# The first branch and its projection weights as rounded pairs, projected in three passes

## Chip, core and metric

One NeuronCore of a Trainium2 chip runs the program. The metric is the device time of one execution in microseconds. The engines have queues of their own and are tied by semaphores: TensorE (PE in the rows; PEld is its weight load), VectorE (DVE), ScalarE (ACT), GpSimd (POOL) and SyncE (SP), which issues nearly all DMAs.

## What is computed

Two layers of a diffusion block on 256 latent tokens and 256 context tokens of width 1024. The second layer computes latent tokens only, apart from the keys and values of the context. What matters here is the merge: four mixers (pooling, differential attention, spatial gating, neighbourhood attention) give branches of width 512, each is projected to 1024, multiplied by a sigmoid gate and summed.

```python
def merge(branches, gates, w_br, w_out):
    B, T, _ = gates.shape
    br = jnp.stack(branches, axis=2)
    proj = jnp.einsum('btie,ied->btid', br, w_br)
    gsig = jax.nn.sigmoid(gates.reshape(B, T, N_BRANCH, D_MODEL))
    return jnp.sum(gsig * proj, axis=2) @ w_out
```

Each layer then runs an expert-choice mixture of 16 experts (three 1024 x 1024 matrices each), and the block ends with an RMSNorm. All data is float32. The first branch in the merge order is the pooling mixer: `y = d @ w_pool * scale`.

## The kernel before

**Stages.** Per layer: norm and modulation of the tokens; 36 chunks of the input projection (`w_units`, line 123), each a ring item of 128 x 1024 weights; the merge loop (`MERGE`); the output projection; router; expert packs that stream the expert weights through six places and a few added ones.

**Rounded pairs.** Most matmuls run in three passes (`three`, line 953): both operands are split into a high part, rounded to the type f32r, and a low part, the rest, also f32r; the products high x high, high x low and low x high are summed. The high part is made by ACT (`high`, whose instruction is line 1526; `projection_high`, 1710; `branch_high`, 1698), the low part by DVE (`low`, 1955; `projection_low`, 2282; `branch_low`, 2274). A chunk's pair lies in one of two buffers `wr`. DVE's low part waits for ACT's high part, and TensorE waits for the low part.

**Merge units.** There are 32 units n per layer, 8 for each branch. A unit has three events on TensorE, in this order: `gates 0` and `gates 1` (together one chunk of the gate projection in three passes) and `proj` (the branch projection, four steps over the 512 branch columns). ACT takes the tanh of the gates (line 1726) after `gates 1` and then rounds the chunk for unit n+2 (1526). DVE multiplies gate and projection (2316), and then makes that chunk's low part (1955). For the first branch (n < `SPLIT` = 8) the projection is a plain f32 matmul from the ring slot and the unrounded branch (tile names `ring_par` and `arena`). For the other branches it is three passes from `arena_r`/`nab_r` tiles, and the pair of weights for unit n+1 is made at the end of unit n, in two buffers used in turn.

**Attention slots.** The first 16 units also carry attention: slots of scores (line 945, `arena`), maximum (DVE 2251), exponentials (ACT 1671), normalisation (DVE 2224 to 2228, or 2233 and 2235), transposes (TensorE 1182), a copy (ACT 1683 or DVE 2259) and the product with the values. `unit_events` spreads a unit's slots over its three events: with one slot it stands behind `proj`; with two, behind `gates 0` and `proj`; with three, behind each. Layer 0 has 38 slots in 16 units, layer 1 has 22. Slot i does the scores of block i and the transposes of block i-1, so the exponentials and the normalisation of block i-1 run between two slots. The order on every engine is the order in which the code is written; no scheduler moves anything.

**Places.** `spare` (4096 columns) holds sums of modulation weights while the input projection runs (`weighted`), one of the added expert places later (`xspace[2]`), and nothing in the merge's first units of layer 0. `load_items` feeds the ring of six slots in order; `EARLY_LOADS` names the merge units at which expert loads of four pieces are put between ring items.

Of the kernel before, what the change touches and what calls it, by code (L numbers as in the profile page):

```python
# [29 lines left out]
EARLY_LOADS = (((20, 8),), ((1, 8), (6, 5), (17, 2), (21, 9), (26, 0)))  # L30
# [244 lines left out]
def build(nc, A, out):  # L275
# [7 lines left out]
    with ctx:  # L283
# [35 lines left out]
        lgT, shT = selp[:, 0:128], selp[:, 128:256]  # L319
        spare = sb("spare", [128, 4 * D])  # L320
# [31 lines left out]
        split_hi = {2: 4, 1: 5, 3: 4}  # L352
        br_hi_of = [{i: arena_r[:, u, :].rearrange("p (k t) -> p k t", k=4) for i, u in split_hi.items()},
# [3 lines left out]
        br_lo_of = {i: arena_r[:, i, :].rearrange("p (k t) -> p k t", k=4) for i in split_hi}  # L357
# [42 lines left out]
        def weighted(l, a, s):  # L400


            if a < 3:
                place_ = a if l else 2 * (a % 2) + s
                return spare[:, place_ * D:(place_ + 1) * D]
            if a == 4 and s == 1:
                return nab_all[:, 2 * D:3 * D]
            first = 2 * s if a == 3 else 4
            return work[:, first:first + 2, :].rearrange("p a b -> p (a b)")
# [153 lines left out]
        wbr_hi = signal("wbr_hi", NM - SPLIT, NM - SPLIT)  # L563
        wbr_lo = signal("wbr_lo", NM - SPLIT, NM - SPLIT)
# [102 lines left out]
        def branch_items(n):  # L667

            if n < SPLIT - 2:
                return [n]  # L670
            return [n, n + 1] if n == SPLIT - 2 else [m for m in (n + 1,) if m < NM]

        def wbr(n):

            return (wbr_early if n < HALF else wbr_late)[:, n % 2, :, :]
# [11 lines left out]
        for l in range(L):  # L687
# [4 lines left out]
            for u in MERGE[l]:  # L692
                item("chunk", l, NW + u["n"] + 2, w_lo.at(l, NW + u["n"] + 3))
                for n in branch_items(u["n"]):
                    item("br", l, n, projs.at(l, n + 1) if n < SPLIT else wbr_lo.at(l, n - SPLIT + 1))
# [67 lines left out]
        def _(sync):  # L763
# [76 lines left out]
            for l in range(L):  # L840
# [26 lines left out]
                def load_extra(n, pieces=1, c=0):  # L867
# [9 lines left out]
                    elif e == 2:  # L877
                        sync.wait_ge(*mod_total.at(l, 3))
# [64 lines left out]
        def _(pe):  # L943
# [114 lines left out]
            for l in range(L):  # L1058
# [8 lines left out]
                def free(bank):  # L1067
                    if bank in held:
                        o = held[bank]
                        pe.wait_ge(*own(o, w_act, w_dve).at(l, o["nth"]))  # L1070

# [161 lines left out]
                for u in MERGE[l]:  # L1233
                    n, j, v = u["n"], NW + u["n"], u["v"]
                    mod_work(l, PLAN_N, n)
                    for what, arg in unit_events(u):
# [11 lines left out]
                        elif what == "proj":  # L1248
                            if n:
                                pe.wait_ge(*gated.at(l, n))  # L1250
                            b = MERGE_ORDER[u["p"]]
                            if n < SPLIT:
                                br = take(("br", l, n))
                            else:
                                pe.wait_ge(*wbr_lo.at(l, n - SPLIT + 1))
                                pe.wait_ge(*branch_lo.at(l, 4 * u["p"]))
                            for k in range(4):
                                c = slice(k * 128, (k + 1) * 128)
                                if n < SPLIT:
                                    i = mm(PS[:, 6, 0:tok], br[:, c], branches[:, b, k, 0:tok], k == 0, k == 3)  # L1260
                                else:
                                    i = three(PS[:, 6, 0:tok], wbr(n)[:, 0, c], wbr(n)[:, 1, c],
                                              br_hi_of[l][b][:, k, 0:tok], br_lo_of[b][:, k, 0:tok], k == 0, k == 3, False)
# [247 lines left out]
        def _(act):  # L1511
# [80 lines left out]
            for l in range(L):  # L1592
# [13 lines left out]
                for u in units:  # L1606
# [8 lines left out]
                    if u["kind"] == "pool":  # L1615
                        g = u["g"]
                        act.wait_ge(*aux_sum.at(l, n_aux))
                        nc.scalar.activation(region["pz"][:, g, 0:tok], bank[:, 0:tok], ACT.Copy,
# [82 lines left out]
                def projection_high(n):  # L1701
# [5 lines left out]
                    if n >= SPLIT + 2:  # L1707
                        act.wait_ge(*projs.at(l, n - 1))
                    act.wait_ge(*pv.at(l, nb // 2 if n < HALF else nb))
                    nc.scalar.activation(wbr(n)[:, 0, :], ring[:, slot, 0:512], ACT.Copy).then_inc(wbr_hi.sem, 1)  # L1710

                for u in MERGE[l]:
# [4 lines left out]
                    for e, (what, arg) in enumerate(unit_events(u)):  # L1717
# [4 lines left out]
                        elif what == "gates" and arg == 1:  # L1722
# [217 lines left out]
        def _(dve):  # L1940
# [17 lines left out]
            def accumulate(l, a, k):  # L1958
# [6 lines left out]
                if l == 0 and k == 0 and a == 2:  # L1965
# [147 lines left out]
            for l in range(L):  # L2113
# [30 lines left out]
                for u in units:  # L2144
# [7 lines left out]
                    n_aux += u["kind"] in AUX  # L2152
                    if u.get("by") == "dve":
# [123 lines left out]
                def projection_low(n):  # L2277
# [3 lines left out]
                    dve.wait_ge(*wbr_hi.at(l, n - SPLIT + 1))  # L2281
# [12 lines left out]
                for u in MERGE[l]:  # L2294
# [6 lines left out]
                    for e, ((what, arg), after) in enumerate(zip(events, events[1:] + [(None, None)])):  # L2301
# [28 lines left out]
                    if n >= SPLIT:  # L2330
# [277 lines left out]
```

## Time and profile before

| | us |
|---|---|
| median of 3 runs | 1996.17 |
| the runs | 1995.66 to 1997.66 |
| profiled execution | 1995.39 |
| its span, first to last instruction | 1993.6 |

| engine | busy us | share |
|---|---|---|
| TensorE | 1841.6 | 92% |
| DVE | 815.9 | 41% |
| ACT | 441.8 | 22% |
| GpSimd | 114.4 | 6% |

The share is an average over very different stages. The mixers take roughly 40 to 650 us and 1140 to 1520 us; the two expert stages lie behind them, with the DMA rate near 428 GB/s. In layer 0 units 0 to 7 lie between about 252 and 367 us, in layer 1 between about 1297 and 1368 us. The chain that ended last is 69% TensorE, 22% DMA and 4% DVE.

### The profile page before, as it was taken

How to read it: one execution, taken by the hardware profiler on the slowest of the kernel's cores; microseconds unless marked ns; L12 is line 12 of the kernel's file. 1: busy time of each engine (PE TensorE's matmuls, PEld its weight loads, DVE VectorE, ACT ScalarE, POOL GpSimd, SP SyncE). 2: the span in 40 equal slices, each digit the busy share in tenths (PEclk: the TensorE clock that was granted, in tenths of full speed). 3: DMA queues.
4: the chain of work that ended last, by engine and by line, in shares of the span. 5: the costliest groups of instructions: out<-in, count | busy, mean ns of one | idle time of the engine just before them, and what ended most of it. 6: DMA issues, size and time to landing. Idle time of an engine off the chain costs nothing.

```text
span 1993.6 us, 26913 instructions
## 1 busy us (share of the span) xinstructions
PE 1841.6 (92%) x11196; PEld 1088.7 (55%) x11196; DVE 815.9 (41%) x1249; ACT 441.8 (22%) x774; POOL 114.4 (6%) x135
## 2 busy tenths in 40 slices
PE   7999999999999999999898899999999988888786
PEld 4888766677888432233222488877897222222222
DVE  3666655665854322222211468567656010101001
ACT  3312244443222200000000342344443000000000
POOL 1080000000000000000000033000000000000000
PEclk9999999999999999999999899999999999999999
DMA  9525411113747899999999666643578999999997
GB/s 365 189 98 176 134 67 51 53 64 116 249 147 285 354 393 427 430 427 429 428 429 428 256 206 223 210 149 106 177 277 338 375 428 427 429 427 429 428 428 295
DMA packets 79662, 565.55 MB, mean 284 GB/s; under 512 B 8952, under 2 KB 9104, under 8 KB 54736
## 3 DMA queue, kind: packets, MB, share of 16 engines
q1 hardware_dynamic: 78512, 557.72, 70.8%
q0 software_dynamic: 512, 4.40, 0.6%
q10 hardware_dynamic: 544, 2.10, 0.3%
q8 instruction: 69, 1.13, 0.2%
q14 instruction: 25, 0.20, 0.0%
HBM read 563.11 MB, written 1.07 MB: 283 GB/s over the span
## 4 chain that ended last, share of the span: by engine, by line
PE 69%; DMA 22%; DVE 4%; issue 2%; ACT 1%; SPq 1%; POOL 0%; DVEq 0%; ACTq 0%
PE PS L945 44%; PE PS L1445 19%; DMA e_h<-in_moe_w 11%; DMA arena<-in_moe_w 9%; DMA e_wr<-in_moe_w 2%; PE PS L1388 2%; PE PS L1182 1%; DMA ring_par<-in_w_mod 1%; PE PS L1204 1%; PE PS L1000 1%; PE PS L1032 0%; PE PS L1415 0%; DVE small L2251 0%; SPq L865 0%; DVE hTr L2044 0%
## 5 line engine op out<-in xcount | busy, mean ns | idle before, releaser
L945 PE MATMUL PS<-hTr,wr 128*128 128x512 f32 (+1 forms) x2688 | 515.6, 348 | 3.5 <-DVE hTr L2044 2.2
L945 PEld LDWEIGHTS PS<-hTr,wr 128*128 128x128 f32 x2688 | 426.9, 190 | 69.5 <-issue 7.9
L1445 PE MATMUL PS<-arena 128*32 128x512 f32 x1200 | 257.6, 617 | 30.1 <-DMA e_wr<-in_moe_w 14.6
L1445 PE MATMUL PS<-e_h,arena 128*32 128x512 f32 x1088 | 245.8, 620 | 28.8 <-DMA e_h<-in_moe_w 14.3
L1955 DVE TENSOR_TENSOR wr<-ring_par,wr 128x1024 fp32r<-128x1024 f32 x150 | 187.4, 1249 | 151.5 <-ACT wr L1526 151.0
L1526 ACT ACTIVATE wr<-ring_par 128x1024 fp32r<-128x1024 f32 x151 | 159.5, 1056 | 298.5 <-PE PS L945 276.1
L1445 PE MATMUL PS<-arena,nab 128*32 128x512 f32 x1088 | 195.1, 599 | 11.3 <-DMA arena<-in_moe_w 8.6
L1445 PE MATMUL PS<-e_wr,arena 128*32 128x512 f32 x656 | 188.6, 605 | 12.7 <-DMA e_h<-in_moe_w 12.0
L945 PE MATMUL PS<-wr,hTr 128*128 128x512 f32 x816 | 188.6, 391 | 0.0
L2466 DVE TENSOR_TENSOR x_work<-x_work,PS 128x512 f32<-128x512 f32 x72 | 45.7, 683 | 345.2 <-PE PS L945 345.2
L945 PEld LDWEIGHTS PS<-wr,hTr 128*128 128x128 f32 x816 | 152.0, 188 | 33.1 <-issue 0.9
L1445 PEld LDWEIGHTS PS<-arena 128*32 128x32 f32 x1200 | 66.3, 113 | 171.4 <-issue 152.6
L1445 PEld LDWEIGHTS PS<-e_h,arena 128*32 128x32 f32 x1088 | 65.9, 114 | 130.0 <-issue 114.1
L1797 ACT ACTIVATE arena<-PS 128x512 f32<-128x512 f32 x24 | 13.0, 594 | 471.6 <-PE PS L1445 471.6
L1445 PEld LDWEIGHTS PS<-arena,nab 128*32 128x32 f32 x1088 | 53.2, 111 | 105.4 <-issue 99.6
L2493 DVE TENSOR_TENSOR nab<-PS,arena 128x512 f32<-128x512 f32 x24 | 15.5, 686 | 219.5 <-PE PS L1445 219.5
L1445 PEld LDWEIGHTS PS<-e_wr,arena 128*32 128x32 f32 x656 | 49.8, 111 | 80.7 <-issue 80.7
L1445 PE MATMUL PS<-e_h,nab 128*32 128x512 f32 x352 | 82.9, 625 | 9.3 <-DMA e_h<-in_moe_w 8.7
L1671 ACT ACTIVATE x_work<-PS,small 128x512 f32<-128x512 f32 (+1 forms) x96 | 58.3, 613 | 117.2 <-DVE small L2251 117.2
L2316 DVE SCALAR_TENSOR_TENSOR x_work<-x_work,PS 128x512 f32<-128x512 f32 (+1 forms) x56 | 32.1, 573 | 119.0 <-PE PS L945 118.8
L1976 DVE SCALAR_TENSOR_TENSOR spare<-ring_par,cond,spare 128x1024 f32<-128x1024 f32 x63 | 80.1, 1299 | 1.3
L2481 DVE TENSOR_TENSOR arena<-arena,PS 128x512 f32<-128x512 f32 x24 | 15.4, 684 | 148.4 <-PE PS L1445 148.4
(225 smaller groups left out, 1782.2 us busy)
## 6 DMA issues: line engine op xcount, KB each, us to landing
arena<-in_moe_w SPq DMA_DIRECT2D x89, 2048.0 KB, 17.3
e_h<-in_moe_w SPq DMA_DIRECT2D x57, 2048.0 KB, 17.3
ring_par<-in_w_in SPq DMA_DIRECT2D x136, 512.0 KB, 3.5
e_wr<-in_moe_w SPq DMA_DIRECT2D x30, 2048.0 KB, 17.2
ring_par<-in_w_mod SPq DMA_DIRECT2D x92, 512.0 KB, 4.5
ring_par<-in_w_br SPq DMA_DIRECT2D x64, 256.0 KB, 3.5
ring_par<-in_w_out SPq DMA_DIRECT2D x16, 512.0 KB, 3.8
ring_par<-in_moe_w SPq DMA_DIRECT2D x4, 2048.0 KB, 12.6
```

What stands on the lines that cost most here:

```text
L945: return nc.tensor.matmul(o, a, b, start=first, stop=last)
L1000: i = nc.tensor.matmul(dst, stationary, src, start=first, stop=last, tile_position=(0, 32 * j), skip_group_check=True)
L1182: i = nc.tensor.transpose(PS[:, 2 + u["t"] % 2, kt * 128:(kt + 1) * 128], p_t[:, b % 2, u["a"], kt * 128:(kt + 1) * 128], ident)
L1204: i = nc.tensor.matmul(PS[64 * u["a"]:64 * u["a"] + 64, 4, c], region["nv"][:, m0 + kt, f:f + 64], at[:, u["t"] % 2, keys], start=(kt == 0 ...
L1388: ins = nc.tensor.matmul(PS[s * W:(s + 1) * W, 6 + h, :], selp[:, m * W:(m + 1) * W], xn[:, at_tile(m), h * 512:(h + 1) * 512], start=(j = ...
L1445: ins = nc.tensor.matmul(PS[r:r + CAP, bank + h, :], src[:, k, r:r + CAP], space[:, kk * D + h * 512:kk * D + (h + 1) * 512], start=(k == ...
L1526: nc.scalar.activation(wr[:, j % 2, 0, :], ring[:, slot, :], ACT.Copy).then_inc(w_hi.sem, 1)
L1671: ins = nc.scalar.activation(p_t[:, i_ % 2, a, 0:nk], PS[:, a, 0:nk], ACT.Exp, bias=nmx[:, i_ % 2, a:a + 1], accum_out=rs[:, i_ % 2, a:a + 1])
L1955: nc.vector.tensor_tensor(wr[:, j % 2, 1, :], ring[:, slot, :], wr[:, j % 2, 0, :].bitcast(f32), ALU.subtract).then_inc(w_lo.sem, 1)
L1976: i = nc.vector.scalar_tensor_tensor(out=o, in0=ring[:, slot, :], scalar=c, in1=o, op0=ALU.mult, op1=ALU.add)
L2316: nc.vector.scalar_tensor_tensor(out=dst, in0=sgt[:, n % 2, 0:tok], scalar=1.0, in1=PS[:, 6, 0:tok], op0=ALU.add, op1=ALU.mult)\
L2466: nc.vector.tensor_tensor(xs_, xs_, PS[:, comb_bank(l, j, h) + s, :], ALU.add)\
```

## The change

The first branch gets the form of the others. ACT writes the pooling mixer's output rounded into the upper half of `spare` (`pool_hi`) instead of its old place, and DVE makes the low part from the same PSUM bank, with the signal `pool_lo`; the bank is free only after that. The projection weights of units 0 to 7 are split into a pair in the lower half of `spare` (`wbr_first`, two buffers), and TensorE projects in three passes. The pair for unit 0 is made within unit 0 (between `gates 1` and `proj`), that for unit n+1 at the end of unit n. Ring items for the weights come one unit earlier. In layer 1 the sums of modulation weights use two places instead of three, and the expert that took `spare` at units 1 to 4 is loaded at units 10 to 13, once projection 8 is done.

```diff
-EARLY_LOADS = (((20, 8),), ((1, 8), (6, 5), (17, 2), (21, 9), (26, 0)))
+EARLY_LOADS = (((20, 8),), ((6, 5), (10, 8), (17, 2), (21, 9), (26, 0)))
...
+        pool_hi = spare_r[:, 2048:4096].rearrange("p (k t) -> p k t", k=4)
...
+        for by_branch in br_hi_of:
+            by_branch[0] = pool_hi
+        br_lo_of = {i: arena_r[:, i, :].rearrange("p (k t) -> p k t", k=4) for i in range(NBR)}
+        wbr_first = spare_r[:, 0:2048].rearrange("p (a b c) -> p a b c", a=2, b=2)
...
-                place_ = a if l else 2 * (a % 2) + s
+                place_ = a % 2 if l else 2 * (a % 2) + s
...
-            if n < SPLIT - 2:
-                return [n]
-            return [n, n + 1] if n == SPLIT - 2 else [m for m in (n + 1,) if m < NM]
+            return [0, 1] if n == 0 else [m for m in (n + 1,) if m < NM]
...
-                    item("br", l, n, projs.at(l, n + 1) if n < SPLIT else wbr_lo.at(l, n - SPLIT + 1))
+                    item("br", l, n, wbr_lo.at(l, n + 1))
...
-                        sync.wait_ge(*mod_total.at(l, 3))
+                        sync.wait_ge(*projs.at(l, SPLIT))
...
+                        if o["kind"] == "pool":
+                            pe.wait_ge(*pool_lo.at(l, o["g"] + 1))
...
+                            pe.wait_ge(*wbr_lo.at(l, n + 1))
                             if n < SPLIT:
-                                br = take(("br", l, n))
+                                pe.wait_ge(*pool_lo.at(l, 4))
...
                             for k in range(4):
                                 c = slice(k * 128, (k + 1) * 128)
-                                if n < SPLIT:
-                                    i = mm(PS[:, 6, 0:tok], br[:, c], branches[:, b, k, 0:tok], k == 0, k == 3)
-                                else:
-                                    i = three(PS[:, 6, 0:tok], wbr(n)[:, 0, c], wbr(n)[:, 1, c],
-                                              br_hi_of[l][b][:, k, 0:tok], br_lo_of[b][:, k, 0:tok], k == 0, k == 3, False)
+                                i = three(PS[:, 6, 0:tok], wbr(n)[:, 0, c], wbr(n)[:, 1, c],
+                                          br_hi_of[l][b][:, k, 0:tok], br_lo_of[b][:, k, 0:tok], k == 0, k == 3, False)
...
+                        act.wait_ge(*mod_total.at(l, 2))
+                        nc.scalar.activation(pool_hi[:, g, 0:tok], bank[:, 0:tok], ACT.Copy,
...
-                    if n >= SPLIT + 2:
+                    if n >= 2 and n not in (SPLIT, SPLIT + 1):
                         act.wait_ge(*projs.at(l, n - 1))
-                    act.wait_ge(*pv.at(l, nb // 2 if n < HALF else nb))
+                    if n < SPLIT:
+                        act.wait_ge(*mod_total.at(l, 3))
+                    if n >= SPLIT:
+                        act.wait_ge(*pv.at(l, nb // 2 if n < HALF else nb))
...
-                            if n == SPLIT - 1:
-                                projection_high(SPLIT)
-                    if n >= SPLIT:
+                            if n in (0, SPLIT - 1):
+                                projection_high(n + n % 2)
+                    if n != SPLIT - 1:
                         projection_high(n + 1)
...
+                    if u["kind"] == "pool":
+                        g = u["g"]
+                        dve.wait_ge(*w_act.at(l, u["nth"]))
+                        nc.vector.scalar_tensor_tensor(out=br_lo_of[0][:, g, 0:tok], in0=PS[:, u["bank"], 0:tok],
+                                                       scalar=par[:, P_PSC + g:P_PSC + g + 1],
+                                                       in1=pool_hi[:, g, 0:tok].bitcast(f32), op0=ALU.mult,
+                                                       op1=ALU.subtract).then_inc(pool_lo.sem, 1)
...
+                        elif what == "gates" and arg == 1 and n == 0:
+                            projection_low(0)
...
-                    if n >= SPLIT:
+                    if n != SPLIT - 1:
                         projection_low(n + 1)
```

ACT's queue around unit 0 of layer 0, before. L1671 are exponentials, L1726 is the tanh of the gates, L1526 the rounding of the next gate chunk, L1683 the copy of transposed probabilities:

```order
L1671 ACT_TABLE_LOAD
L1671 ACTIVATE x_work,small<-PS,small 128x512 x2
L1726 ACTIVATE x_work<-PS 128x512
L1526 ACTIVATE wr<-ring_par 128x1024
L1671 ACTIVATE x_work,small<-PS,small 128x512 x2
L1683 ACTIVATE x_work<-PS 128x512
```

The same piece after; the line numbers have moved (1671 is 1676, 1726 is 1734, 1526 is 1530, 1683 is 1688), and L1718 is the high part of projection weights:

```order
L1676 ACT_TABLE_LOAD
L1676 ACTIVATE x_work,small<-PS,small 128x512 x2
L1734 ACTIVATE x_work<-PS 128x512
L1530 ACTIVATE wr<-ring_par 128x1024
L1718 ACTIVATE spare_r<-ring_par 128x512
L1676 ACTIVATE x_work,small<-PS,small 128x512 x2
L1688 ACTIVATE x_work<-PS 128x512
L1718 ACTIVATE spare_r<-ring_par 128x512
```

The weights of unit 0 are rounded behind the tanh and the chunk of unit 2, those of unit 1 behind the last slot's copy.

DVE's queue at the border of units 0 and 1 in layer 0, before. L2251 is a slot's maximum, L2224 to L2228 the normalisation of a block, L2316 gate times projection, L1955 the low part of a gate chunk:

```order
L2251 TENSOR_REDUCE small<-PS 128x2
L2224 RECIPROCAL small<-small 128x2
L2225 TENSOR_TENSOR small<-small 128x1
L2226 TENSOR_SCALAR x_work<-x_work,small 128x512
L2228 SCALAR_TENSOR_TENSOR x_work<-x_work,small 128x512
L2316 SCALAR_TENSOR_TENSOR x_work<-x_work,PS 128x512
L2251 TENSOR_REDUCE small<-PS 128x2
L1955 TENSOR_TENSOR wr<-ring_par,wr 128x1024
L2224 RECIPROCAL small<-small 128x2
```

And after (2251 is 2266, 2224 is 2239, 2316 is 2333, 1955 is 1963; L2297 is the low part of projection weights):

```order
L2266 TENSOR_REDUCE small<-PS 128x2
L2297 TENSOR_TENSOR spare_r<-ring_par,spare_r 128x512
L2239 RECIPROCAL small<-small 128x2
L2240 TENSOR_TENSOR small<-small 128x1
L2241 TENSOR_SCALAR x_work<-x_work,small 128x512
L2243 SCALAR_TENSOR_TENSOR x_work<-x_work,small 128x512
L2333 SCALAR_TENSOR_TENSOR x_work<-x_work,PS 128x512
L2266 TENSOR_REDUCE small<-PS 128x2
L1963 TENSOR_TENSOR wr<-ring_par,wr 128x1024
L2297 TENSOR_TENSOR spare_r<-ring_par,spare_r 128x512
L2239 RECIPROCAL small<-small 128x2
```

A low part stands ahead of each reciprocal that follows a unit's end, and one more ahead of the first.

## Rows read from the trace of the kernel before

**Rows 1.** Stretches of 100 us: window, length, busy us per engine, granted clock, DMA share, GB/s.
```profile
300.00:400.00 100.00, 94.25 (x493) 63.43 (x492) 59.59 (x112) 41.73 (x103) 3.93 (x3) 1.00 0.15 51
...
1300.00:1400.00 100.00, 92.22 (x663) 73.78 (x662) 70.61 (x120) 50.73 (x112) 2.95 (x2) 1.00 0.35 121
```

**Rows 2.** Timeline, TensorE, layer 0: start, length, projections and what follows them.
```profile
315.74 3.60 PE L945 MATMUL PS<-arena,ring_par 128*128 128x512 f32 x8
...
319.27 0.70 PE L945 MATMUL PS<-arena 64*128 64x256 f32 x4
...
379.12 2.91 PE L945 MATMUL PS<-arena_r 128*128 128x512 f32 x12
381.96 1.13 PE L945 MATMUL PS<-arena 64*128 64x512 f32 x4
```

**Rows 3.** Timeline, TensorE, layer 1: projections and what follows them.
```profile
1323.23 1.89 PE L945 MATMUL PS<-arena,ring_par 128*128 128x256 f32 x8
...
1325.05 1.13 PE L945 MATMUL PS<-arena 64*128 64x512 f32 x4
...
1391.82 1.59 PE L945 MATMUL PS<-arena_r 128*128 128x256 f32 x12
...
1393.34 1.13 PE L945 MATMUL PS<-arena 64*128 64x512 f32 x4
```

**Rows 4.** Timeline, unit 0 of layer 0 and of layer 1.
```profile
258.28 3.60 PE L945 MATMUL PS<-arena,ring_par 128*128 128x512 f32 x8
...
258.48 0.60 ACT L1726 ACTIVATE x_work<-PS 128x512 f32<-128x512 f32 x1 [0.25 <-PE PS L945]
...
258.98 1.05 ACT L1526 ACTIVATE wr<-ring_par 128x1024 fp32r<-128x1024 f32 x1
...
1300.53 1.89 PE L945 MATMUL PS<-arena,ring_par 128*128 128x256 f32 x8
...
1301.00 1.05 ACT L1526 ACTIVATE wr<-ring_par 128x1024 fp32r<-128x1024 f32 x1
```

**Rows 5.** Groups by line: count, busy us, mean ns; rounding of projection weights.
```profile
L1710 ACT ACTIVATE arena_r<-ring_par 128x512 fp32r<-128x512 f32 x16 | 10.1, 633 | 0.0
...
L2282 DVE TENSOR_TENSOR arena_r<-ring_par,arena_r 128x512 fp32r<-128x512 f32 x16 | 11.0, 689 | 5.2 <-ACT arena_r L1710 5.2
```

**Rows 6.** Timeline, layer 0, slot 1 and the transposes of slot 2.
```profile
265.59 0.59 ACT L1683 ACTIVATE x_work<-PS 128x512 f32<-128x512 f32 x1
265.73 0.17 DVE L2224 RECIPROCAL small<-small 128x2 f32<-128x2 f32 x1 [0.38 <-ACT x_work L1671]
...
266.64 0.75 DVE L2228 SCALAR_TENSOR_TENSOR x_work<-x_work,small 128x512 f32<-128x512 f32 x1
...
268.27 0.60 PE L1182 MATMUL PS<-cst,x_work 128*128 128x128 f32 x4
```

**Rows 7.** Timeline, borders of units 2 and 3 (layer 0), 1 and 2 (layer 1).
```profile
297.34 0.75 DVE L2228 SCALAR_TENSOR_TENSOR x_work<-x_work,small 128x512 f32<-128x512 f32 x1
...
299.51 0.60 PE L1182 MATMUL PS<-cst,x_work 128*128 128x128 f32 x4
...
1313.02 0.75 DVE L2228 SCALAR_TENSOR_TENSOR x_work<-x_work,small 128x512 f32<-128x512 f32 x1
...
1314.18 0.60 PE L1182 MATMUL PS<-cst,x_work 128*128 128x128 f32 x4
```

**Rows 8.** Timeline, ACT, roundings of the second branch in unit 7, both layers.
```profile
349.70 1.16 ACT L1698 ACTIVATE arena_r<-arena 128x512 fp32r<-128x512 f32 x2
...
1356.73 0.73 ACT L1698 ACTIVATE arena_r<-arena 128x256 fp32r<-128x256 f32 x2
```

**Rows 9.** Timeline, TensorE, layer 1's expert stage; then a stretch as in group 1.
```profile
1614.00 8.76 PE L1445 MATMUL PS<-e_h,nab 128*32 128x512 f32 x32 [2.99 <-DMA e_h<-in_moe_w]
...
1937.01 7.06 PE L1445 MATMUL PS<-e_h,arena 128*32 128x512 f32 x32 [1.90 <-DMA e_h<-in_moe_w]
...
1614.00:1619.00 5.00, 5.00 (x16) 1.56 (x18) 0.00 (x0) 0.00 (x0) 0.00 (x0) 0.66 1.01 429
```

More of the change, by code:

```diff
@@ L319, in build @@
         lgT, shT = selp[:, 0:128], selp[:, 128:256]
+        with ExitStack() as first_branch:
+            spare_r = sb("spare_r", [128, 4 * D], f32r, first_branch)
         spare = sb("spare", [128, 4 * D])
@@ L356, in build @@
                      3: x_work_r[:, 4 * D + 4 * 512:4 * D + 6 * 512].rearrange("p (k t) -> p k t", k=4)}]
-        br_lo_of = {i: arena_r[:, i, :].rearrange("p (k t) -> p k t", k=4) for i in split_hi}
+        for by_branch in br_hi_of:
+            by_branch[0] = pool_hi
+        br_lo_of = {i: arena_r[:, i, :].rearrange("p (k t) -> p k t", k=4) for i in range(NBR)}
+        wbr_first = spare_r[:, 0:2048].rearrange("p (a b c) -> p a b c", a=2, b=2)
         wbr_early = arena_r[:, 6, :].rearrange("p (a b c) -> p a b c", a=2, b=2)
@@ L562, in build @@
         branch_lo = signal("branch_lo", 12, 12)
-        wbr_hi = signal("wbr_hi", NM - SPLIT, NM - SPLIT)
-        wbr_lo = signal("wbr_lo", NM - SPLIT, NM - SPLIT)
+        pool_lo = signal("pool_lo", 4, 4)
+        wbr_hi = signal("wbr_hi", NM, NM)
+        wbr_lo = signal("wbr_lo", NM, NM)
         m_hi = signal("m_hi", KD, KD)
@@ L667, in branch_items @@
         def branch_items(n):
-            if n < SPLIT - 2:
-                return [n]
-            return [n, n + 1] if n == SPLIT - 2 else [m for m in (n + 1,) if m < NM]
+            return [0, 1] if n == 0 else [m for m in (n + 1,) if m < NM]
         def wbr(n):
-            return (wbr_early if n < HALF else wbr_late)[:, n % 2, :, :]
+            return (wbr_first if n < SPLIT else wbr_early if n < HALF else wbr_late)[:, n % 2, :, :]
         def mod_item(l, n, k):
@@ L1251, in _ @@
                             b = MERGE_ORDER[u["p"]]
+                            pe.wait_ge(*wbr_lo.at(l, n + 1))
                             if n < SPLIT:
-                                br = take(("br", l, n))
+                                pe.wait_ge(*pool_lo.at(l, 4))
                             else:
-                                pe.wait_ge(*wbr_lo.at(l, n - SPLIT + 1))
                                 pe.wait_ge(*branch_lo.at(l, 4 * u["p"]))
@@ L1617, in _ @@
                         act.wait_ge(*aux_sum.at(l, n_aux))
-                        nc.scalar.activation(region["pz"][:, g, 0:tok], bank[:, 0:tok], ACT.Copy,
+                        act.wait_ge(*mod_total.at(l, 2))
+                        nc.scalar.activation(pool_hi[:, g, 0:tok], bank[:, 0:tok], ACT.Copy,
                                              scale=par[:, P_PSC + g:P_PSC + g + 1]).then_inc(w_act.sem, 1)
@@ L1964, in accumulate @@
                     dve.wait_ge(extra_used, sum(EXTRA[:l]))
-                if l == 0 and k == 0 and a == 2:
+                if k == 0 and a == 2:
                     dve.wait_ge(*mod_total.at(l, 1))
@@ L2280, in projection_low @@
                     slot, _ = item_at["br", l, n]
-                    dve.wait_ge(*wbr_hi.at(l, n - SPLIT + 1))
+                    dve.wait_ge(*wbr_hi.at(l, n + 1))
                     nc.vector.tensor_tensor(wbr(n)[:, 1, :], ring[:, slot, 0:512], wbr(n)[:, 0, :].bitcast(f32),
```

## The prediction

> **What bounds the kernel now.** I read the table of stretches first. In the mixer stretches [rows 1] TensorE is busy 94% and 92% of 100 us while the DMA share is 0.15 and 0.35; the expert stages that follow load weights at the full DMA rate, from places that the end of each mixer frees. So what the mixer gains or loses moves the end by about the same amount, once per layer. The changed work sits in the first 8 of 32 merge units of each mixer, between attention slots. TensorE works through its queue in order, but it is closely fed by ScalarE (ACT) and VectorE (DVE) there, so I then read the timeline at each unit's border. A TensorE saving counts only where no such feed ends last.
>
> **What it removes.** In layer 0 a projection in plain f32 starts at 315.74 and the next work at 319.27: 3.53 us. The three-pass form of the same shape, already used by later units, goes from 379.12 to 381.96: 2.84 us [rows 2]. That is 0.69 us a unit. In layer 1 it is 1323.23 to 1325.05 (1.82) against 1391.82 to 1393.34 (1.52): 0.30 us a unit [rows 3]. All 16 together give 8 x 0.69 + 8 x 0.30 = 7.9 us at most.
>
> The Trainium skill (FP8 and Floating Point Precision, TensorE Precision Notes) says that true FP32 takes four passes through the array. Three passes instead of four would be an estimated 25% off, 0.88 and 0.46 us a unit, or 10.7 us in all, and the sum below would be 2.3 us lower; the trace's three-pass units are slower than that, and the measured spacing decides.
>
> **What it adds, first: a bubble in unit 0 of each layer.** Unit 0 runs its second half of gates and then its projection at once: the projection starts at 258.28, the gates' tanh on ACT only at 258.48, and ACT's rounding of the next gate chunk (L1526) at 258.98, 1.05 us long [rows 4]. In the changed order the high part of the first projection's weights is queued on ACT behind both, and DVE's low part behind that, and TensorE's projection waits for it. ACT takes a next instruction about 0.1 us before the end of one, so: high part at 258.98 + 0.94 = 259.92, 0.63 long; low part at 260.58, 0.69 long [rows 5]; TensorE at 261.3. Against 258.28 that is 3.04, and 0.08 more for starting from idle: 3.1 us. In layer 1: gates end 1300.53, rounding 1301.00 [rows 4], high 1301.94, low 1302.60, TensorE 1303.3, and again 0.08: 2.9 us. Both 6.0 us. Nothing covers them: the order on TensorE has nothing between gates and projection.
>
> **Second: one more link at each unit's border.** Every unit's end now holds one ACT rounding (0.63) and one DVE rounding (0.69) for the next unit [rows 5], ahead of DVE's normalisation of the last slot's probabilities. In slot 1 of layer 0, ACT's copy starts at 265.59 and DVE's reciprocal at 265.73. Changed: high at 266.09, low at 266.75, reciprocal at 267.36, so 1.63 us later; the normalisation that ended at 266.64 + 0.75 = 267.39 ends at 269.02, and the transposes of 268.27 start at 269.08: 0.8 us lost [rows 6]. The same 1.63 us against the slack of each border:
> - layer 0, units 1 to 2, 3 to 4, 4 to 5 and 5 to 6: the timeline shows more slack than that, or a wait for GpSimd that covers it. Nothing.
> - unit 2 to 3: the normalisation ends at 297.34 + 0.75 = 298.09, transposes at 299.51 [rows 7], which a shorter projection would put at 298.82: they come at 299.78, so 0.96 lost.
> - unit 6 to 7: the extra high part goes ahead of the two L1698 roundings at 349.70 [rows 8] and pushes the score chain by its 0.63. Behind it unit 7 waits for ACT and DVE, so that unit's 0.69 is not gained.
> - layer 1, unit 0 to 1: no copy in between, the border gets 1.14 and loses 0.23, and the 0.30 of unit 1 goes with it. Unit 1 to 2: DVE ends at 1313.02 + 0.75 = 1313.77, the transposes start at 1314.18 [rows 7]; with 1.63 they come at 1315.47: 1.29 lost. Unit 6 to 7: the two L1698 at 1356.73 [rows 8] move, the normalisation behind them had no slack: 0.84, and unit 7's 0.30 is not gained. Others have slack.
>
> Layer 0: 3.1 + 0.8 + 0.96 + 0.63 - 7 x 0.69 = +0.66 us. Layer 1: 2.9 + 0.23 + 1.29 + 0.84 - 6 x 0.30 = +3.46 us. Together +4.1 us. Each of the six border waits lies between 0 and the whole 1.63; they sum to 4.75, bounds 0 and 9.8. I take the worked values, since each comes from the times at its own border.
>
> **Third: edits at nothing.** The first branch's low part (4 DVE instructions per layer, the nearest row 0.69 us [rows 5]) stands in the projection stage, between chunk matmuls during which DVE waits for ACT's rounding anyway. If that cover were gone it would be at most 8 x 0.69 = 5.5 us. The added expert place in layer 1 loads at units 10 to 13 instead of 1 to 4, four pieces of 512 KB on SP's queue between ring items, in a stretch whose DMA share is 0.35 [rows 1]; projection 8, for which SP now waits, is done when it gets there. The ring's items are loaded some three units ahead, and one more projection item before chunk 3 does not change who is waited for.
>
> **The clock.** In layer 1's expert stage twelve runs of 32 matmuls stand behind an idle of 1.90 to 2.99 us, the first at 1614.00, the last at 1937.01. Eight of them took 8.4 to 8.8 us, as the first (8.76), and four 7.06, as the last [rows 9]. Over the first 5 us of the first one the mean granted clock was 0.66 [rows 9]: it stood at 1.2 GHz for most of 4 us and then at 2.4. The fall costs 8.76 - 7.06 = 1.7 us each time. The two bubbles are idles of the same length (2.8 to 3.0 us) in stretches that now run at 1.00 [rows 1]. I take one fall of two: +1.7 us. None happens with a chance of about 1 in 9, both with 4 in 9.
>
> The Trainium skill (TensorE: Matmul & The Clock Gate, Part 1) says the clock is halved after TensorE was idle, and that the point varies from run to run because the monitor runs freely. The trace agrees (8 of 12). By the rule alone each bubble may cost the fall or not, and the sum is +4.1 to +7.5.
>
> **Sum.** +4.1 + 1.7 = +5.8 us. Against the profiled execution (1995.39 us, span 1993.6) that is 2001.2; the median of the runs is 0.8 us above it, so 1996.17 + 5.8 = **2002.0 us**, 0.3% slower. A measurement of this kernel can tell about 0.2% (4 us) from no change.
>
> **Rivals.**
> - *The border waits do not arise* and the savings count in full: DVE often idles before its reciprocal, and if ACT ran the extra rounding in its own idle time the link would hide there. Then 6.0 - 7.9 = -1.9 us, with one clock fall -0.2, with two +1.5: 1994.3 to 1997.7, within 0.2%. Against it: the order places both roundings ahead of the reciprocal at every border. Chance 0.17.
> - *Not slower: the first weights are ready in time.* The high part of unit 0 needs only a loaded ring item and the third modulation sum, both long there; queued ahead of the gates' tanh it would end before 258.28 and 1300.53, and from that point there is no bubble and no clock fall. Then +4.1 - 6.0 = -1.9: 1994.3; without the border waits too -7.9: 1988.3, which is faster. The order of ACT says otherwise. Chance 0.06, half of it faster.
> - *DVE and ACT become the bound of the eight units.* If each of 14 borders costs its whole 1.63, 6.0 + 22.8 - 7.9 = +20.9: 2017. Against it: the slack at half of them. Chance 0.03.
> - *The late expert place collides.* If its 2 MB came when DMA is full, at the rate of rows 9 it would cost 4.9 us more: about 2007. Against it: the DMA share of 0.35. Chance 0.03.
>
> **How the numbers follow.** My case has 0.71: 2002.0, from 2000.3 (no fall) to 2003.7 (two falls), each give or take 1.7 us for the border waits. About 0.04 of it ends under 0.2%. The range 1998.6 to 2005.4 holds that case and cuts the rivals off on both sides. Faster 0.03, within 0.2% 0.17 + 0.03 + 0.04 = 0.24, slower 0.73.
>
> **What would show it.** In the profile after: a TensorE idle of about 2.9 us before the first three-pass projection in each layer, ended by DVE's rounding into `spare_r`; projections of 2.84 and 1.52 us; the second transposes of layer 0 and those of unit 2 in layer 1 waiting for DVE by 0.8 and 1.3 us; the granted clock at 0.5 for some 3 us behind one or both bubbles; layer 0's mixer about even, layer 1's some 3.5 us longer; the expert stages the same length. I would be wrong if the bubbles are under 2 us, or if transposes do not wait.

## The result and the profile after

| | before | after |
|---|---|---|
| median, us | 1996.17 | 2005.52 |
| runs | 1994.25 to 1997.66 | 2004.55 to 2009.56 |
| span of the profiled execution | 1993.6 | 2002.9 |

The ratio is 1.0051, 95% interval 1.004 to 1.0063: 9.4 us slower. I had forecast 2002.0 and a range up to 2005.4, so the direction was right, the size was not, and the time lies just above the range. A second series gave 2005.2 against 1996.17 (ratio 1.0044, 1.003 to 1.0058), so the size belongs to the change.

To see where the time is, I cut each execution at five starts of ACT's rounding of a gate chunk (line 1530 after, 1526 before), the same instruction in every kernel. In the kernel before these starts are at 251.79, 357.35, 638.33, 1297.90, 1363.23 and 1516.03 us. The first and the fourth stretch are the first branch's eight units, up to unit 7's gates.

| stretch, us | layer 0, first 8 units | layer 0, later units | layer 0's experts and layer 1's projection | layer 1, first 8 units | layer 1, later units |
|---|---|---|---|---|---|
| before | 105.56 | 280.98 | 659.57 | 65.33 | 152.80 |
| after | 108.07 | 281.00 | 658.85 | 72.83 | 152.80 |
| after, second profile | 107.79 | 280.99 | 659.34 | 74.12 | 153.25 |

Layer 0 loses 2.5 us and layer 1 loses 7.5 us, both where the changed code is. The middle stretch gives 0.7 us back; over all twelve profiles of this study it lies between 658.0 and 662.1 whatever was edited. The scatter arises in layer 0's expert stage: between the after profile and the longest one (662.1) the whole 3.2 us come about between 641 and 1133 us, and from there to 1300 us the two run together to 0.1 us. So the 0.7 us are scatter. The stretches as in [rows 1] show it too (window, length, busy us of PE, PEld, DVE, ACT, POOL, then granted clock, DMA share, GB/s):

```profile
300.00:400.00 100.00, 92.33 (x508) 67.43 (x506) 62.97 (x120) 46.03 (x111) 3.93 (x3) 1.00 0.18 56
1300.00:1400.00 100.00, 86.11 (x639) 69.75 (x639) 68.88 (x115) 49.53 (x107) 2.95 (x2) 0.98 0.36 122
```

TensorE's busy time in layer 1's stretch fell from 92.22 to 86.11 us: it waits more. The clock is no longer 1.00.

**The bubbles.** The timeline of unit 0, layer 0, answering [rows 4] and [rows 5] (start, length, engine, line, what it writes and reads; in brackets the idle before it and what ended it):

```profile
255.44 3.03 PE L950 MATMUL PS<-hTr,wr 128*128 128x512 f32 x12
...
258.50 0.60 ACT L1734 ACTIVATE x_work<-PS 128x512 f32<-128x512 f32 x1 [0.24 <-PE PS L950]
259.00 1.05 ACT L1530 ACTIVATE wr<-ring_par 128x1024 fp32r<-128x1024 f32 x1
259.94 0.62 ACT L1718 ACTIVATE spare_r<-ring_par 128x512 fp32r<-128x512 f32 x1
260.59 0.69 DVE L2297 TENSOR_TENSOR spare_r<-ring_par,spare_r 128x512 fp32r<-128x512 f32 x1 [3.81 <-ACT spare_r L1718]
...
261.34 0.50 PE L950 MATMUL PS<-spare_r 128*128 128x512 f32 x1 [2.88 <-DVE spare_r L2297]
```

Gates end, then tanh, chunk, high part and low part follow in a chain, and TensorE waits 2.88 us for its end. In layer 1 the same wait is 2.66 us. The clock right behind both, in 3 us each:

```profile
261.34:264.34 3.00, 3.00 (x8) 2.42 (x9) 1.42 (x4) 0.00 (x0) 0.00 (x0) 0.60 0.00 0
1305.50:1308.50 3.00, 3.00 (x14) 2.42 (x16) 0.42 (x1) 0.52 (x1) 0.00 (x0) 0.65 0.00 0
```

A mean of 0.60 and 0.65 says that TensorE stood at the lower of its two levels, 1.2 GHz (a granted clock of 0.5), for most of the 3 us. The first projection of layer 0 therefore takes from 261.34 to 265.88 us, 4.54, where the next one takes 2.87 (276.39 to 279.26).

**The borders.** The second transposes of layer 0 and those of unit 2 in layer 1, for [rows 6] and [rows 7], wait for DVE's normalisation:

```profile
273.13 0.66 PE L1189 MATMUL PS<-cst,x_work 128*128 128x128 f32 x4 [0.62 <-DVE x_work L2243]
...
1322.64 0.66 PE L1189 MATMUL PS<-cst,x_work 128*128 128x128 f32 x4 [1.09 <-DVE x_work L2243]
```

**What I had not listed.** Layer 1, from the end of the projection stage to unit 4:

```profile
1299.01 0.48 DVE L2164 SCALAR_TENSOR_TENSOR arena_r<-PS,ring_par,spare_r 128x256 fp32r<-128x256 f32 x1
1299.71 2.93 PEld L950 LDWEIGHTS PS<-hTr,wr 128*128 128x128 f32 x24 [0.27 <-issue]
...
1313.02 0.69 DVE L2297 TENSOR_TENSOR spare_r<-ring_par,spare_r 128x512 fp32r<-128x512 f32 x1 [0.90 <-ACT spare_r L1718]
...
1313.82 0.36 PE L950 MATMUL PS<-spare_r 128*128 128x256 f32 x1 [0.95 <-issue]
...
1331.99 0.36 PE L950 MATMUL PS<-spare_r 128*128 128x256 f32 x1 [0.38 <-issue]
```

The first two rows: DVE's low part of the last quarter of the pooling branch ends at 1299.49, and only then do unit 0's gates start (the word "issue" names no releaser; the order of the program has a wait for that low part there). The third and fourth row: in unit 1 the gates are over and the projection waits 0.95 us. By the order of the program it waits for its own weights, and DVE's low part of them ends at 1313.71. Units 3, 4 and 6 wait in the same way, 0.38, 0.19 and 0.19 us. The table of waits (who waited for whom, us in total, times, longest) adds the four up in its second row; in the third are two waits for the normalisation, the 1.09 of above and one of 0.41 that the kernel before has too:

```profile
PE PS L950 <- DVE spare_r L2297: 2.7, 1, 2.7
PE PS L950 <- issue: 1.7, 4, 1.0
...
PE PS L1189 <- DVE x_work L2243: 1.5, 2, 1.1
```

### The profile page after: what moved, and what is told of

It reads as the page before. It is cut to its first block, busy times and chain, and to the rows that moved or that the text cites. A ratio compares the mean times of both kernels' runs of the same rounds, so it can differ in the third digit from the quotient of the medians.

```text
span 2002.9 us, 27110 instructions
## 1 busy us (share of the span) xinstructions
PE 1834.9 (92%) x11260; PEld 1098.7 (55%) x11260; DVE 829.8 (41%) x1273; ACT 449.8 (22%) x790; POOL 114.7 (6%) x135
## 4 chain that ended last, share of the span: by engine, by line
PE 67%; DMA 23%; DVE 5%; issue 2%; ACT 2%; SPq 1%; POOL 0%; DVEq 0%; ACTq 0%
PE PS L950 43%; PE PS L1449 18%; DMA e_h<-in_moe_w 17%; DMA arena<-in_moe_w 4%; DMA e_wr<-in_moe_w 2%; PE PS L1392 1%; PE PS L1189 1%; PE PS L1211 1%; PE PS L1005 1%; DVE small L2266 1%; DMA ring_par<-in_w_mod 1%; ACT x_work L1676 0%; PE PS L1037 0%; SPq L870 0%; PE PS L1419 0%
```

## Experiments

Theory A: TensorE waits for the pairs because of where they stand in ACT's and DVE's queues, and the idle of the bubbles brings the clock down. The rivals: the clock falls have another cause (B for the filled bubble), or the added roundings load ACT and DVE so much that the chain of the slots moves wherever they stand (B and D). Each experiment is cut like the table above; the differences in text are against the changed kernel unless it says otherwise. "Before" is measured again next to each group of runs (1996.17, 1997.0 and 1996.71 us), and each run is compared with the one beside it.

### The first pair early

```diff
+                if l in (0, 1):
+                    projection_high(0)
                 for u in MERGE[l]:
...
+                if l in (0, 1):
+                    projection_low(0)
                 for u in MERGE[l]:
```

(The two calls inside unit 0 are gone.)

> The changed kernel with one step moved: in both layers the pair of unit 0 is rounded ahead of the merge loop (ACT right behind its last copy of the projection stage, DVE behind its last low part there) instead of behind the tanh and the chunk of unit 2. Theory A (the order of ACT's and DVE's queues makes the two bubbles, and each bubble the fall of the clock behind it): no idle before either first projection, granted clock 1.00 behind it, and the stretch from unit 0's gates to unit 1's gates becomes shorter than before the change by 0.69 us in layer 0 and by 0 to 0.3 in layer 1. Against the changed kernel that is 4.08 + 0.69 = 4.8 us and 4.42 + 0.30 less up to 0.33 for the gates of unit 0 = 4.4 us, together 9.2: 1996.3 us, the same as before the change. Theory B (the clock falls have nothing to do with the bubbles, or ACT and DVE can't make the pair there without holding up the gates): only the idle goes, 2.88 + 2.66 = 5.5 us: 2000.0, or less goes.

Measured: 1997.47 against 1997.0 us (ratio 1.0005, 0.9996 to 1.0014). Of theory A's 9.2 us, 8.9 came back: the loss went from 9.4 to 0.5 us, which can't be told from none. In the timeline of layer 0 the pair lies in idle time of both engines, and the projection starts with no idle; the granted clock over its first 3 us is 1.00:

```profile
253.32 0.62 ACT L1718 ACTIVATE spare_r<-ring_par 128x512 fp32r<-128x512 f32 x1
...
254.45 0.68 DVE L2299 TENSOR_TENSOR spare_r<-ring_par,spare_r 128x512 fp32r<-128x512 f32 x1
...
258.36 0.39 PE L950 MATMUL PS<-spare_r 128*128 128x512 f32 x1
```

The first eight units take 103.37 us in layer 0 (-4.7, as expected) and 68.52 in layer 1 (-4.3). Behind them, in layer 0, this profile loses 2.9 us that the changed one does not: an idle of 2.65 us at 370.72, which every kernel here has, was followed this time by half the clock. The same 3 us in this kernel and, at its place, in the kernel before:

```profile
370.72:373.72 3.00, 3.00 (x8) 1.19 (x8) 0.48 (x2) 0.69 (x1) 0.00 (x0) 0.50 0.00 0
```
```profile
372.81:375.81 3.00, 3.00 (x27) 1.90 (x28) 1.72 (x4) 0.69 (x1) 0.00 (x0) 1.00 0.01 3
```

### The bubble filled

```diff
+                            if n == 0:
+                                for _ in range((12, 20)[l]):
+                                    mm(PS[:, 6, 0:tok], tokens_of(l, 0, 0, 0, 128), tokens_of(l, 0, 0, 0, tok), True, True)
                             pe.wait_ge(*wbr_lo.at(l, n + 1))
```

> The changed kernel, and in each layer TensorE runs matmuls that nobody reads (12 of 128x512 in layer 0, 20 of 128x256 in layer 1, of the type f32r) between unit 0's gates and its projection, where it waits for the pair. The wait stays, and only the idle goes. Theory A (the clock falls because of the idle): granted clock 1.00 behind both, and the two falls of 1.7 and 1.6 us don't come: 2002.2 us. Theory B (the falls come from elsewhere, or cost nothing in the end): 2005.5, granted clock again 0.5 to 0.6 behind the first projections.

Measured: 2005.22 against 1997.0 us (ratio 1.0038, 1.0024 to 1.0052). The projection starts 0.1 us later than in the changed kernel, 261.44 for 261.34, behind matmuls and 0.16 us of idle, and the clock stays:

```profile
258.40 2.88 PE L950 MATMUL PS<-hTr 128*128 128x512 f32 x12
261.44 0.50 PE L950 MATMUL PS<-spare_r 128*128 128x512 f32 x1 [0.16 <-DVE spare_r L2302]
```
```profile
261.44:264.44 3.00, 3.00 (x14) 2.20 (x14) 1.42 (x4) 0.00 (x0) 0.00 (x0) 1.00 0.00 0
1307.27:1310.27 3.00, 3.00 (x18) 2.11 (x19) 0.62 (x2) 0.52 (x1) 0.00 (x0) 1.00 0.02 5
```

The first eight units take 106.53 and 71.54 us, 1.54 and 1.29 less. One profile alone could be luck, since such idles go without a fall too. But six profiles of this study have no bubble ahead of the first projections (this one and the five of the kernels with the first pair early), and in all twelve places the clock is 1.00; with a bubble it fell in five places of six. So theory A holds for the mechanism: the falls come with the idle. The total I had expected, 2002.2, did not come. In the profiled run (2005.45 us) the middle stretch took 662.06 us, the longest of all, which takes 3.2 us back; for the four runs without a profile nothing shows where the gain went. The interval holds both the 3 us gained and no gain at all, so the total decides nothing here.

### The first high part ahead of the chunk

```diff
+                            if n == 0:
+                                projection_high(0)
                             if n < NM - 1:
                                 high(l, NW + n + 2)
-                            if n in (0, SPLIT - 1):
-                                projection_high(n + n % 2)
+                            if n == SPLIT - 1:
+                                projection_high(SPLIT)
```

> The changed kernel with the high part of unit 0's weights queued on ACT between the tanh and the chunk of unit 2, not behind the chunk. Both bubbles lose the chunk's rounding: 2.88 - 0.94 = 1.9 us in layer 0, 2.66 - 0.94 = 1.7 us in layer 1. Theory A (a shorter idle brings the fall less often, as in layer 1's expert stage, where idles of 1.9 us went without one): no fall in either layer or in one, 2005.5 less 1.9 less 1.6 to 3.3: 2000.3 to 2002. Theory B (any idle of some us there brings the fall): both falls stay, 2003.6.

Measured: 2002.91 against 1996.17 us (ratio 1.0032, 1.002 to 1.0044), 2.6 us less than the changed kernel. Both bubbles shrank by one chunk's rounding, to 1.93 and 1.72 us. Behind the first the clock fell, behind the second it did not:

```profile
260.63:263.63 3.00, 3.00 (x9) 2.39 (x10) 1.41 (x4) 0.16 (x1) 0.00 (x0) 0.64 0.00 0
1308.47:1311.47 3.00, 3.00 (x18) 2.10 (x19) 0.62 (x2) 1.45 (x2) 0.00 (x0) 1.00 0.02 7
```

The eight units give 0.96 us in layer 0 (the bubble alone) and 2.42 in layer 1 (the bubble and a fall of 1.5). This is theory A's "in one" in the trace. The total lies between the two theories (2002.0 with one fall by A, 2003.6 by B) and doesn't decide. One profile can't give a chance for a given length, and none is claimed.

### The changed kernel again

No edit.

> The changed kernel once more, with a second profile. Both theories: the two bubbles of 2.88 and 2.66 us and the same waits at the borders to 0.1 us, since they follow from the queues. Theory A (the falls behind the bubbles are as good as sure): granted clock 0.5 to 0.7 in the 3 us behind both again, 2005.5. Theory B (a fall comes in about 2 of 3 such idles, as I forecast): at least one missing in about half of the profiles, 1.6 us less each.

Measured: 2005.2 us, idles of 2.87 and 2.66 us, and both falls again (0.53 and 0.52 in the 3 us behind them). Over all twelve profiles of this study the two mixers have 30 idles of 1.7 us or more, and 17 of them were followed by the lower clock; of the four bubbles of the changed kernel in its two profiles it was four of four. That is more than my 2 in 3, but four cases don't refute it (at 2 in 3 all four fall with a chance of 0.2), so A and B stay open. The second profile differs from the first by 1.3 us in layer 1's first eight units, behind an idle of 1.21 us at 1347.51 where the clock was 0.85 over 3 us.

### The pairs inside the units

As the first pair early, and for units 1 to 7:

```diff
+                        elif what == "proj" and n < SPLIT - 1:
+                            projection_high(n + 1)
...
+                            if n < SPLIT - 1:
+                                projection_low(n + 1)
                             dve.wait_ge(*sigs.at(l, n + 1))
```

(The calls at the unit's end stay for the later units only.)

> As first_pair_early, and the pairs of units 1 to 7 are rounded inside the unit ahead of them: ACT's high part behind the tanh and the chunk (or behind the middle slot, where there are three), DVE's low part ahead of its wait for the projection, not at the unit's end behind the last slot. Theory A: the waits at the borders (layer 0: 0.8, 0.9 and 0.5 us; layer 1: 0.96, 1.3, 0.3, 0.1 and 0.8) go too, and all 16 projections give back their 0.69 and 0.30 us: 7.9 us under the kernel before, less 0.3 for a wait for the branch's low part in layer 1: 1988.6, 0.4% faster than before the change, and 17 us under the changed kernel. Theory B (the added roundings load ACT and DVE so much that the slots' chain moves wherever they stand): between 1994 and 2000, with transposes still waiting for DVE in the eight units.

Measured: 1992.18 against 1997.0 us (ratio 0.9979, 0.997 to 0.9988). That is 4.8 us faster than before the change, where theory A had 7.6. Layer 0 did what theory A said: 101.21 us, 4.35 less than before the change, the border waits gone but for 0.17 us. Layer 1 took 65.05, only 0.28 less than before the change. There DVE's order in unit 1 is:

```profile
1304.71 0.69 DVE L2301 TENSOR_TENSOR spare_r<-ring_par,spare_r 128x512 fp32r<-128x512 f32 x1
...
1305.32 0.42 DVE L2341 SCALAR_TENSOR_TENSOR arena<-x_work,PS 128x256 f32<-128x256 f32 x1
...
1305.90 1.23 DVE L2270 TENSOR_REDUCE small<-PS 128x2 f32<-128x1024 f32 x1 [0.16 <-DVE arena L2341]
...
1308.66 1.13 PE L950 MATMUL PS<-arena 64*128 64x512 f32 x4 [1.38 <-ACT x_work L1676]
```

The low part pushes gate times projection, that pushes the maximum, and the scores wait 1.38 us for exponentials. So in layer 1 theory B had half a point: the place that is free in layer 0 isn't there. Twelve gate matmuls take 1.68 us here and 3.00 in layer 0, and the low part takes 0.69 in both.

Another 1.0 us of theory A's sum can't be gained in this way: unit 7's 0.69 and 0.30. The stretches that hold unit 7's projection are as long as in the kernel before (280.99 and 152.81 us for 280.98 and 152.80), because the wait behind that projection grows by what it gives: in layer 0 the scores wait 0.94 us for exponentials where it was 0.29, in layer 1 the product with the values waits 2.55 us for DVE where it was 2.27.

### The low part at the unit's end in layer 1

Against the kernel of the section before, on DVE (in layer 1 the call at the unit's end comes back for all units):

```diff
-                            if n < SPLIT - 1:
+                            if l == 0 and n < SPLIT - 1:
                                 projection_low(n + 1)
```

> As pairs_inside_units, with one difference in layer 1: DVE's low part of the next unit's weights stands behind the low part of the chunk at the unit's end, while ACT's high part stays inside the unit. Theory C (in pairs_inside_units layer 1 gained only 0.65 us of some 2.4, because DVE's low part stood ahead of gate times projection and of the slot's maximum: scores waited 1.38 us for exponentials where it was 0.79): there DVE waits for the exponentials anyway, 0.4 us at most are lost at a border, and layer 1 gains another 0.8 to 1.5 us: about 5.5 to 6 us under the kernel before. Theory D (DVE is the bound of these units, its 0.69 us costs wherever it stands): no gain against pairs_inside_units, transposes wait for DVE instead of the scores.

Measured: 1991.2 against 1996.17 us (ratio 0.9975, 0.9966 to 0.9984). Layer 1's eight units take 64.01 us, 1.04 less than with the low part inside and 1.32 less than before the change; layer 0 is unchanged at 101.19. (By this cut the section before had gained 0.28 us in layer 1, not the 0.65 of the expectation.) The totals of the two kernels, 1.0 us apart, can't be told from each other, but the stretch and the waits can: theory C holds for layer 1. The whole gain, 5.0 us, is a little under its 5.5 to 6. The projections of units 1, 3, 4 and 6, which had waited 0.95, 0.38, 0.19 and 0.19 us in the changed kernel, start here with no idle ahead of them, so it was their own pairs that they had waited for. The low part now runs while ACT computes exponentials, and the scores' wait is the old one:

```profile
1305.63 0.69 ACT L1676 ACTIVATE x_work<-PS,small 128x512 f32<-128x512 f32 x1 [2.17 <-DVE small L2270]
...
1306.64 0.69 DVE L2301 TENSOR_TENSOR spare_r<-ring_par,spare_r 128x512 fp32r<-128x512 f32 x1
...
1307.12 1.13 PE L950 MATMUL PS<-arena 64*128 64x512 f32 x4 [0.79 <-ACT x_work L1676]
```

### Units 9 to 15 too

The conditions become `n != SPLIT - 1 and n < HALF - 1` on ACT, and the same with `l == 0` on DVE.

> As low_part_at_unit_end_l1, and the pairs of units 9 to 15 are made in the same places, which they were not in the kernel before. Its trace shows the same waits there: in layer 1 two projections of one-slot units wait 0.41 and 0.47 us for their own pair. Theory A (the link at the border costs there too): 0.9 to 2 us less than low_part_at_unit_end_l1. Theory B (the second branch's units, with the neighbourhood bias added on DVE, have no room inside): no gain, or up to 2 us slower.

Measured: 1987.81 against 1996.17 us (ratio 0.9963, 0.9949 to 0.9976), 8.4 us and 0.37% faster than before the change, the best kernel of this study. Against the section before, theory A had 0.9 to 2 us; the trace shows 2.6, all of it in layer 1's later units, which went from 152.80 (where no fall is among them) to 150.18 us. Three projections there had waited for their own pair, 1.29 us together; where the rest comes from was not traced. Two rows, of the kernel before (unit 9 waits for its pair) and of this one (it doesn't):

```profile
1380.47 1.67 PE L945 MATMUL PS<-arena_r 128*128 128x256 f32 x12 [0.41 <-issue]
```
```profile
1374.96 1.59 PE L950 MATMUL PS<-arena_r 128*128 128x256 f32 x12
```

Layer 0's later units gained nothing. They show 1.6 us more, all of it in the two units that hold the old idle of 2.61 us, behind which the clock fell (0.72 over 3 us); the rest of the stretch takes 244.0 us in both kernels.

### The later units alone

The kernel before the change, with the pairs of units 9 to 15 moved as in the last one.

> The kernel before the change, its first branch still projected in plain f32, with one thing from also_units_8_to_14: the pairs of units 9 to 15 are made inside the units ahead of them. It tells how much of that kernel's gain belongs to the change and how much to this. Theory A (the two are independent): layer 1's units 8 to 15 become 2.7 us shorter, layer 0's stay, 1993.5 us; the change itself, with its pairs placed well, is then worth 5.6 us. Theory B (the later units gained only because the units ahead of them had moved): within 0.5 us of the kernel before.

Measured: 1994.28 against 1996.71 us (ratio 0.9989, 0.998 to 0.9998). Layer 1's later units take 150.12, 2.7 less, and the other stretches are those of the kernel before but for the fall at the old idle (layer 0's later units 282.46). Theory A: of the 8.4 us, 2.4 belong to this. For the change with its pairs placed well that leaves 5.9 by the medians; the two first stretches give 5.7 (4.3 and 1.3), and the kernel without the later units had measured 5.0. So it is worth 5 to 6 us.

### The last low part of the branch first

DVE's low part of the last quarter of the pooling branch goes ahead of the copy of chunk 34, on top of the best kernel.

> As also_units_8_to_14, with DVE's low part of the last quarter of the pooling branch ahead of the copy of chunk 34, not behind it. Theory A (in layer 1 TensorE waits 0.27 us ahead of unit 0's gates for that low part): the 0.3 us go, seen in the trace only: 1987.5. Theory B (the wait is for something else): the idle stays.

Measured: 1989.59 against 1996.71 us (ratio 0.9966, 0.9954 to 0.9978), which can't be told from 0.9963. Layer 1's gates follow at once, so the wait was for that low part:

```profile
1291.71 6.09 PE L950 MATMUL PS<-hTr,wr 128*128 128x256 f32 x48
...
1298.01 0.39 PE L950 MATMUL PS<-spare_r 128*128 128x256 f32 x1 [0.20 <-DVE spare_r L2307]
```

But the 0.3 us weren't gained: the projection now waits 0.20 us for the first pair, which had been ready in time only because the gates were late. The eight units take 64.02 us, as before.

### The late expert place alone

The kernel before the change, with the new `EARLY_LOADS` and nothing else.

> The kernel before the change with one part of the change alone: the expert of the added place in layer 1 is loaded at units 10 to 13 instead of 1 to 4. Theory A: 1996.2, no difference (within 0.5 us), since the stretch has DMA to spare. Theory B (the late 2 MB pushes the loads of the expert stage): up to 4.9 us slower, 2001, seen as more DMA waits at the start of layer 1's expert stage.

Measured: 1995.91 against 1997.0 us (ratio 0.9997, 0.9988 to 1.0006). No difference that can be told, as theory A said.

## The prediction, point by point

**Right.** The savings: 2.87 us for a projection of layer 0 (276.39 to 279.26; I had 2.84) and 1.53 in layer 1 (1324.56 to 1326.09; 1.52). The Trainium skill (FP8 and Floating Point Precision, TensorE Precision Notes) says that true FP32 takes four passes; the estimate of 25% less, which I had worked out from it, did not come: 0.66 of 3.53 us is 19%. The bubbles: idles of 2.88 and 2.66 us, in the chain that I had worked out, each start within 0.04 us in layer 0. By the starts of the first projection they cost 3.06 us and, with what layer 1 had already lost ahead of it taken off, 2.9 us, for 3.1 and 2.9. The border waits of layer 0, read from the starts of the gates in the two timelines: they came 0.83 and 0.94 us later at the two borders where I had 0.8 and 0.96, and 0.53 in unit 7 where I had 0.63. In layer 1, 1.31 and 0.81 for 1.29 and 0.84. With one fall my sum for layer 0 was 2.4; it lost 2.5. The late expert place cost nothing. Of the rivals, neither "the border waits do not arise" nor "the first weights are ready in time" came.

**The size that was missed.** My case with both falls was 2003.7, and I allowed 1.7 us more for the border waits. The time is 1.8 us above it. Two kinds of waits in layer 1 that I had priced too low or at nothing are worth 2.5: the projections' own waits (2.2) and the branch's low part (0.3).

**Wrong, the number of falls.** I took one fall of two. By my own 2 in 3, one and two were equally likely, so that was a choice without a reason. (The count behind the 2 in 3 was off by one: the trace of before has thirteen such runs of matmuls in the expert stage, and nine took 8.38 us or more.) Both falls came, in both profiles. In layer 1 the fall was worth 1.5 us, and the filled bubble showed 1.54 and 1.29 us for the two. This was inside my range, with 4 in 9.

**Wrong, the step "Others have slack" in layer 1, the step that failed.** At each border I compared the moved normalisation with the transposes that read it. In a unit with one slot nothing stands between the gates and the projection, so the first to wait for the pair is the projection itself. In unit 1 I had 0.23 us for the border, and TensorE lost 0.96; in units 3, 4 and 6 I had counted a gain of 0.30 each, and lost 0.32 and 0.14 and 0.14. Together that is 2.2 us on my sum. The trace of before showed this wait in units that already had pairs: at 1380.47 the projection waits 0.41 us [0.41 <-issue], and more such rows stand at 1399.85 and 1407.90. I had read those units for the projection's length only.

**Wrong, the low part of the branch at nothing.** I had looked at DVE's idle time in the projection stage and not at who waits for the bank. In layer 1 unit 0's gates wait 0.3 us for the last of the four.

**The sum by the runs.** 2002.0, plus 1.5 for the second fall, 2.2 for the projections' own waits, 0.3 for the branch's low part, less 0.7 from the middle stretch, which is scatter: 2005.3, against 2005.52 measured. The terms come from one profile and the time is a median of runs, so the last tenths agree by luck. The edit that hurts most is the place of one pair: moved ahead of the loop in each layer, it takes away 8.9 of the 9.4 us.

## What to carry to other kernels

Before an operand is split on the way to TensorE, ask of every consumer, the direct one first, how long after the producers' other work it comes; units of another shape need their own answer, and units that already have the form show it in the trace. Work for the next unit goes where its engine waits for another one, which may be a different place in each layer. An idle of TensorE of some 2 to 3 us is priced with the clock behind it: where the clock fell behind the bubbles here, that cost about half as much again.

## What the hardware showed

- Idles of 1.7 us and more in the mixers were followed by a granted clock of about half in 17 of 30 cases, at lengths from 1.93 to 2.88 us (a further one of 1.21 us by 0.85). The same idle, at the same place of the same program, went either way: that of 2.56 us behind unit 7 in layer 1 of the changed kernel was followed by 1.00 in its first profile and by 0.50 in its second. The Trainium skill (TensorE: Matmul & The Clock Gate, Part 1) says that the point at which the clock changes varies because the monitor runs freely. The two profiles of the changed kernel agree: behind the bubble of layer 0 the clock was 0.60 over 3 us in one and 0.53 in the other. Each fall cost between 1.3 and 1.7 us where TensorE was the bound and 0.4 to 0.6 behind the idle at about 1366 us in layer 1. Behind the one at about 370 us in layer 0 it cost 1.5 to 1.6 us in three profiles and 2.9 in two, in which the clock was 0.50 over the 3 us behind the idle and over the next 3 us as well.
- Matmuls that nobody reads keep the clock: with 12 and 20 of them in the bubbles it was 1.00 behind both, where it had been 0.60 and 0.65.
- Profiles of kernels that are all but the same in it differ by up to 4 us in one stretch (658.0 to 662.1), which holds layer 0's expert stage. Effects of an edit of 0.3 us are read from the starts of the same instruction in two traces, not from the total.
